# Memory keys and values with both parts of the memory as one 512-column moving operand

### What is the reference?

```python
D_MODEL, N_MEM, MEM_HEADS, MEM_HEAD_DIM, DEPTH = 2048, 256, 4, 128, 2

def memory_kv(mem, lp):
    mn = rms_norm(mem, lp["norm_mem"])
    mem_k = jnp.einsum("bmd,dhe->bmhe", mn, lp["w_mk"])
    mem_v = jnp.einsum("bmd,dhe->bmhe", mn, lp["w_mv"])
    return mem_k, mem_v

def cross_sublayer(x, mem_k, mem_v, lp):
    hn = rms_norm(x, lp["norm_x_pre"])
    q = jnp.einsum("bsd,dhe->bshe", hn, lp["w_xq"])
    s = jnp.einsum("bshe,bmhe->bhsm", q, mem_k).astype(jnp.float32) * MEM_SCALE
    p = jax.nn.softmax(s, axis=-1).astype(mem_v.dtype)
    o = jnp.einsum("bhsm,bmhe->bshe", p, mem_v)
    y = jnp.einsum("bshe,hed->bsd", o, lp["w_xo"])
    return x + rms_norm(y, lp["norm_x_post"])
```

### What does the change do?

For the memory, the upper and the lower activations are read as one moving operand of 2 x 256 columns. One matmul with the upper weights writes both products into the two halves of the bank, and the third product (lower weights) adds to the first half. ScalarE copies the first half to `mkT` or `mvT` and signals `mem_half`; VectorE then adds the second half in `memory_sum`, and only this counts as the evacuation (`u_evac`), which frees the bank and lets `mem_rows` read.

```diff
-    Ahi = at("Ahi", [P, KC, T], A0, F32R)
-    Alo = at("Alo", [P, KC, T], A1, F32R)
+    AHL = at("AHL", [P, 2, KC, T], A0, F32R)
+    Ahi, Alo = AHL[:, 0, :, :], AHL[:, 1, :, :]
...
+    mem_half = C("mem_half", 8)
...
+            def memory_part(u, n, k0, k1):
+
+                s = n % 2
+                bk = U[s]
+                if k0 == 0:
+                    pe.wait_ge(split_lo.sem, split_lo.at(l, u + 1))
+                    pe.wait_ge(u_evac.sem, u_evac.at(l, u - 1))
+                for k in range(k0, k1):
+                    w = slice(k * P, (k + 1) * P)
+                    mm(bk[:, :].rearrange("p (e n) -> p e n", n=NM), whi[:, s, w], AHL[:, :, k, 0:NM],
+                       start=(k == 0), stop=False)
+                    last = mm(bk[:, 0:NM], wlo[:, s, w], Ahi[:, k, 0:NM], start=False, stop=(k == KC - 1))
+                if k1 == KC:
+                    last.then_inc(unit_done.sem, 1)
...
-                part(U_MK + s, s, Ahi[:, :, 0:NM], Alo[:, :, 0:NM], k0, k0 + 4)
+                memory_part(U_MK + s, s, k0, k0 + 4)
...
             for i in range(1, 4):
-                part(U_MV + i, i, *MB, 0, 8)
+                memory_part(U_MV + i, i, 0, 8)
                 mem_rows(2 * i - 1)
-                part(U_MV + i, i, *MB, 8, KC)
+                memory_part(U_MV + i, i, 8, KC)
                 mem_rows(2 * i)
...
-                copy(mkT[:, s, :], U[s % 2][:, 0:NM]).then_inc(u_evac.sem, 1)
+                copy(mkT[:, s, :], U[s % 2][:, 0:NM]).then_inc(mem_half.sem, 1)
...
-                copy(mvT[:, s % 2, :], U[s % 2][:, 0:NM]).then_inc(u_evac.sem, 1)
+                copy(mvT[:, s % 2, :], U[s % 2][:, 0:NM]).then_inc(mem_half.sem, 1)
...
+            def memory_sum(s):
+
+                u, dst = (U_MK + s, mkT[:, s, :]) if s < MH else (U_MV + s - MH, mvT[:, s % 2, :])
+                dve.wait_ge(mem_half.sem, mem_half.at(l, s + 1))
+                dve.wait_ge(u_evac.sem, u_evac.at(l, u))
+                V.tensor_tensor(dst, dst, U[s % 2][:, NM:2 * NM], ALU.add).then_inc(u_evac.sem, 1)
...
             lo(U_MV + 1, 1)
             residual(0, 0)
+            memory_sum(0 + MH)
             lo(U_MV + 2, 0)
             residual(0, 1)
             raw_lower(8, 0, Blo, Bhi, G_XPRE)
+            memory_sum(1 + MH)
             lo(U_MV + 3, 1)
             residual(0, 2)
             raw_lower(8, 1, Blo, Bhi, G_XPRE)
+            memory_sum(2 + MH)
             lo(U_MV + 4, 0)
             residual(0, 3)
             raw_lower(8, 2, Blo, Bhi, G_XPRE)
             raw_lower(8, 3, Blo, Bhi, G_XPRE)
+            memory_sum(3 + MH)
             lo(U_MV + 5, 1)
```

More of the change, by code:

```diff
@@ L1130, in mem_rows @@
                 last.then_inc(mt_mm.sem, 1)
-            MB = (Ahi[:, :, 0:NM], Alo[:, :, 0:NM])
             def squares(half):
@@ L1138, in squares @@
                                             (ssq_add.sem, ssq_add.at(l, 14 * half + 14)))))
-            part(U_MV, 0, *MB, 0, 4)
+            memory_part(U_MV, 0, 0, 4)
             squares(0)
-            part(U_MV, 0, *MB, 4, KC)
+            memory_part(U_MV, 0, 4, KC)
             mem_rows(0)
             for i in range(1, 4):
-                part(U_MV + i, i, *MB, 0, 8)
+                memory_part(U_MV + i, i, 0, 8)
                 mem_rows(2 * i - 1)
-                part(U_MV + i, i, *MB, 8, KC)
+                memory_part(U_MV + i, i, 8, KC)
                 mem_rows(2 * i)
@@ L1783, in block_out @@
                 bk = U[m % 2][:, 0:T]
+                if half == 0 and m == 0:
+                    act.wait_ge(u_evac.sem, u_evac.at(l, U_OUT))
                 if m >= 4:
@@ L2404, in _ @@
             kt_evac(3, 1)
+            memory_sum(0)
             lo(U_MK + 2, 0)
@@ L2418, in _ @@
             ln_silu(0)
+            memory_sum(1)
             lo(U_MK + 3, 1)
@@ L2436, in _ @@
             d_out(5)
+            memory_sum(2)
             lo(U_MK + 4, 0)
@@ L2446, in _ @@
             ln_low(4)
+            memory_sum(3)
             lo(U_MK + 5, 1)
```

### What does the profiler show before the change?

The page is one execution under the profiler, slowest core; times in us unless marked ns, Lnnn a source line. Parts: engine busy times, 40 slices in busy tenths (PEclk is TensorE's granted clock), DMA queues, the critical chain, the costliest instruction groups (busy, mean ns, idle before and its releaser), DMA issues. The chain is left out here.

```text
span 1197.5 us, 25816 instructions
## 1 busy us (share of the span) xinstructions
PE 1147.5 (96%) x10203; PEld 1059.9 (89%) x10203; DVE 894.9 (75%) x1527; ACT 643.2 (54%) x1130; POOL 172.8 (14%) x282
## 2 busy tenths in 40 slices
PE   6999999999999999998879999999999999999988
PEld 6999999999777899987869999999986779999877
DVE  5689988889767544677587998888897674448756
ACT  7474454545457444565565645444545664446554
POOL 1210101010353000032011010101014520001310
PEclk9999999999999999999989999999999999999999
DMA  7795756475568466687447766665754765667852
GB/s 214 187 263 142 220 137 179 121 187 135 167 188 239 140 186 179 188 249 269 119 117 195 201 174 188 163 164 138 187 146 138 219 195 157 181 189 215 266 206 73
DMA packets 318971, 216.13 MB, mean 180 GB/s; under 512 B 21620, under 2 KB 300512, under 8 KB 318298
## 3 DMA queue, kind: packets, MB, share of 16 engines
q1 hardware_dynamic: 301728, 164.64, 50.1%
q0 software_dynamic: 16800, 49.83, 13.2%
q10 hardware_dynamic: 330, 0.11, 0.0%
HBM read 209.31 MB, written 7.15 MB: 181 GB/s over the span
## 5 line engine op out<-in xcount | busy, mean ns | idle before, releaser
L1329 ACT ACTIVATE whi<-stage 128x2048 fp32r<-128x2048 f32 (+2 forms) x157 | 272.9, 1739 | 277.7 <-PE U L691 233.0
L1951 DVE TENSOR_TENSOR wlo<-stage,whi 128x2048 fp32r<-128x2048 f32 x138 | 315.8, 2288 | 130.2 <-ACT whi L1329 130.1
L689 PE MATMUL U<-Ahi,whi 128*128 128x264 f32 x1152 | 333.5, 290 | 1.4 <-DVE wlo L1951 0.8
L690 PE MATMUL U<-Alo,whi 128*128 128x264 f32 x1152 | 327.0, 284 | 0.0
L691 PE MATMUL U<-Ahi,wlo 128*128 128x264 f32 x1152 | 326.5, 283 | 0.0
L689 PEld LDWEIGHTS U<-Ahi,whi 128*128 128x128 f32 x1152 | 217.3, 189 | 5.4 <-DVE wlo L1951 1.7
L690 PEld LDWEIGHTS U<-Alo,whi 128*128 128x128 f32 x1152 | 217.5, 189 | 0.0
L691 PEld LDWEIGHTS U<-Ahi,wlo 128*128 128x128 f32 x1152 | 216.4, 188 | 0.0
L2128 DVE SCALAR_TENSOR_TENSOR acc<-uext,cwall,acc 128x256 f32<-128x256 f32 x464 | 189.2, 479 | 0.4
L689 PE MATMUL U<-Bhi,whi 128*128 128x264 f32 x384 | 109.1, 284 | 0.0
L690 PE MATMUL U<-Blo,whi 128*128 128x264 f32 x384 | 108.9, 284 | 0.0
(11 more groups left out here) (460 smaller groups left out, 2171.8 us busy)
## 6 DMA issues: line engine op xcount, KB each, us to landing
stage<-in_w_in SPq DMA_DIRECT2D x76, 1024.0 KB, 6.0
stage<-in_w_out SPq DMA_DIRECT2D x32, 1024.0 KB, 5.8
stage<-in_w_mk SPq DMA_DIRECT2D x8, 1024.0 KB, 6.2
cp<-in_cache_kv_latent POOLq DMA_DIRECT2D x64, 128.0 KB, 3.1
cp<-in_cache_kv_latent SPq DMA_DIRECT2D x64, 128.0 KB, 2.9
stage<-in_w_mv SPq DMA_DIRECT2D x8, 1024.0 KB, 5.4
Kt<-in_cache_mem_k POOLq DMA_DIRECT2D x16, 512.0 KB, 6.9
stage<-in_w_xq SPq DMA_DIRECT2D x8, 1024.0 KB, 7.1
```

The source lines that it names most:

```text
L689: mm(bk[:, 0:cols], whi[:, s, w], hi[:, k, :], start=(k == 0), stop=False)
L690: mm(bk[:, 0:cols], whi[:, s, w], lo[:, k, :], start=False, stop=False)
L1329: return A_(out, in_, ACT.Copy, scale=scale)
L1951: ins = V.tensor_tensor(wlo[:, s, :], stage[:, s, :], whi[:, s, :].bitcast(F32), ALU.subtract)
```

### How long did it take before?

| | us |
|---|---|
| time, median of 3 | 1199.99 (1197.86 to 1200.74) |
| time span of the profiled execution | 1197.5 |
| TensorE busy | 1147.5 (96%) |
| VectorE busy | 894.9 (75%) |
| ScalarE busy | 643.2 (54%) |
| memory matmuls of 256 columns, each of the three products | x256, mean 281 to 297 ns each |

### Faster or slower?

Change in run time: +1.2%.

The changed kernel takes 1213.14 us (median of 4, 1209.24 to 1215.32) against 1199.39 us (median of 4) of the kernel before: ratio 1.0115, 95% interval 1.0101 to 1.013. It is slower by 13.75 us, and lies outside the range of the prediction, which ended at 1210.5 us.

The account below looks back on a forecast made before the run. It took TensorE, 96% busy, as the bound where the change acts: 7.4 us lost to the wait, 0 to 1.4 us won, so about 6.5 us slower, 1206.5 us, range 1201 to 1210.5, with a 0.75 chance of slower.

Parts of the forecast that it names:

- The new wait: At mem_rows(7), waiting for VectorE's sum of value unit 3: TensorE idles about 3.7 us more per layer, 7.4 us lost.
- TensorE's clock: Behind the wait at mem_rows(7): the prediction had no term for a slower clock, only the idle time itself, 7.4 us.
- the memory units: Key and value units together: 0 to 1.4 us won, the value units' gain being swallowed by the wait.
- The merged matmul: In 256 memory blocks: 0.011 us saved each, 2.7 us in all, if a cost per instruction; nothing if it goes with columns.
- The other sums: VectorE's sums besides value unit 3's: room ahead of their readers, though the value stage's stream grows by 1.2 us.
- the key units: Memory matmuls for the keys: their gain from merging, at most 1.4 us, stays.

### Why the direction was right and the size was not

The main cause of the loss is one late instruction. Keys and values are turned into rows by TensorE, and the last such turning (mem_rows(7)) stands behind the first quarter of the query unit. With the change it waits for VectorE's sum of the last value unit, and that sum stood in VectorE's stream behind the last lower-part computation of the residual. In the first layer its input was ready near 520.5 us, and it started at 525.96 us. TensorE idles 3.87 and 3.84 us there, against 2.2 us in both layers together before. With that sum alone moved ahead of the last residual, the kernel took 1198.91 us against 1198.03 (ratio 1.0001, 0.9992 to 1.0011), with the merged matmuls and all sums still in it. With nothing but a wait at that place added to the kernel before, it took 1207.74 us (ratio 1.0086, 1.0069 to 1.0103).

**The new wait, said to cost 3.7 us more in each layer.** The mechanism was right, the size about: the idle time grew by 5.5 us over both layers, where the prediction had 7.4. The prediction had set the new end of the sum against the old start of the query unit and taken both as fixed. Counted from the first query matmul, mem_rows(7) came 2.4 us later in the first layer (6.15 against 3.72 us) and 3.1 us later in the second (6.10 against 2.99).

**TensorE's clock, left out of the sum.** This is the step that failed. The prediction priced idle time at its own length and put nothing for the work behind it. In the windows behind each wait the granted clock is down to 0.50 to 0.65 of 2.4 GHz, and the way from mem_rows(7) to the next quarter takes 3.8 us instead of 2.4. So 1.4 us more went in each layer: 5.5 and 2.8 are 8.3 of the 8.5 us by which the two query stretches grew (each from the first matmul of the first query unit to that of the third). With matmuls in place of the idle time the clock stayed full there and the two stretches shrank by 2.6 us. The profiled execution (span 1207.6 us, mean clock 0.992) was the fastest of the four; the three others, at 1212.39 to 1215.32 us, had mean clocks of 0.986 to 0.989. From 0.992 to 0.988 of a 1208 us span is some 10 us more at half clock (0.004 x 1208 x 2), which at half the speed costs up to 5 us, by estimate. That this is what sets them apart is read from the clocks; they have no trace, and the clocks do not order them strictly (1215.32 us has 0.988, 1213.9 us has 0.986). The traced run of the kernel with the merged matmul split again, 1211.22 us with a mean clock of 0.989, shows such a case: the slow stretch behind the first wait was longer (4.30 us to the next quarter instead of 3.79), and TensorE ran at half clock once more near 620 us.

The failed step does not carry the whole miss. With all terms as the profiled execution has them (5.5 us of wait, 2.8 of clock, 1.4 at the key units, 0.2 in the value stretches) the sum is 9.9 us, near 1210 us, just inside the range. Against the 6.5 us of the prediction, the clock adds 2.8 us, the memory units add 2.5 us (1.6 lost where 0.9 was to be won), and the wait takes 1.9 us off. For the 3.9 us from the profiled execution to the median of 1213.14 us there are only the mean clocks to go by, so their cause stays open.

**The merged matmul, said to win up to 0.011 us each.** Nothing was won. The prediction had read the difference between 0.118 us for 256 columns and the 0.107 us of full speed as a cost per instruction; it goes with the columns. A block takes 0.353 us with a matmul of 512 and one of 256 columns, and 0.352 with three of 256, and a value stretch (from the first turning of the keys to the first query matmul) takes 19.3 us either way. The Trainium skill ("TensorE: Matmul & The Clock Gate", section "Wait — 56ns, not 53.3ns?") has a fixed cost of about 2.5 ns for each matmul at the full clock. The extra over full speed is 11 ns for 256 columns here and about twice that for 512, so for these matmuls the measurement decides against a fixed cost of that size. Splitting the merged matmul again while keeping the late sum took 1210.62 us, not distinguishable from the change.

**The other sums, said to have room, and the key units, said to keep a gain of up to 1.4 us.** The value sums ahead of the last one had room: the value stretches grew by 0.08 and 0.10 us. Those of the keys did not: the stretch with the key units (from the first turning of the memory tokens to that of the keys) is 1.4 us longer over both layers, in all six traced kernels with key sums 0.6 to 1.5 us longer, and not longer in the one that got only the added wait. With the last value's sum placed earlier the kernel is as fast as before all the same, since its waits at mem_rows(7) are 1.7 us shorter than before the change (0.5 against 2.2 us). Which part of the key change costs this, the sums or their signals, no run separates.

**What is open.** The sum above leaves 0.2 of the 10.1 us between the profiled spans, but other stretches differ too and only cancel: the changed kernel was 1.1 us late when the first memory tokens were turned, ahead of all new matmuls, where the traced runs with the same code up to there were 0.2 to 2.5 us late, and it made up as much later. The kernel with the change in the keys alone took 1202.9 us (ratio 1.0044), with a pause of 2.78 us among the matmuls against the cached memory keys that has no releaser in the profile, and half clock after it. Pauses of 1.65 to 2.55 us stood at this place in both kernels whose idle time was filled with matmuls, and ate what the full clock had won: they took 1212.7 and 1212.66 us. In every trace the pause ends 2.35 to 2.65 us after the start of a 16,384-byte packet of the instruction queue; that it is late instruction fetch is therefore likely, but no run tests it. How much of the measured 1.15% the half clock behind mem_rows(7) makes up in the time of the whole kernel is therefore not settled.

### What carries over to other kernels?

When work is moved to another engine, look up where in that engine's program order it lands and what that stream waits for just before; here a 0.42 us instruction cost over 10 us in one place and nothing in another, ten instructions of its engine earlier. Price an added stall of a nearly always busy TensorE by its idle time plus the slower stretch behind it, if the profile shows the granted clock falling after idle times. A merge of matmuls that leaves the number of streamed columns as it was should be expected to win only what rows of two different widths show as a cost per instruction.

### What did the runs show of the hardware that was not expected?

- An idle time of 3.9 us of TensorE was followed by 1.2 GHz in the changed kernel, in the kernel before with the added wait, and in that with the split matmul, in both layers. With the same stretch filled by matmuls, down to 0.66 us of idle time, it was not.
- The stretch at half clock was not always equally long: with the wait alone in the kernel before, mem_rows(7) to the next quarter took 4.30 us in the first layer (524.43 to 528.73), in the changed kernel 3.79.
- A pause of TensorE with no releaser stood in the middle of a run of 64-column matmuls in all eight traced kernels, and its place and length changed with the instructions ahead of it: over both layers 1.8 us before, 1.0 after, 1.1 with the early sum, 3.3 with the keys alone, and 4.4 and 3.7 in the two kernels with added matmuls. It ended 2.35 to 2.65 us after the start of a 16,384-byte packet of the instruction queue, in all sixteen cases.
- Those pauses that lasted 1.65 to 2.78 us, among such short matmuls, were followed by half clock too. The idle time of 1.45 us ahead of mem_rows(7) in the kernel before was not.
- In the second layer the changed kernel's first matmuls behind the wait still ran at the full clock (starts 0.12 us apart up to 1119.98 us); the half clock came after them, while in the kernel with the added wait it began during the idle time of the first layer (0.64 of 2.4 GHz in the window 522:524, without a matmul).
- 256 columns cost 0.118 us and 512 columns twice that, some 10% over one column per cycle at 2.4 GHz at either width.
